# Moving a step's probability transposes into the projection unit ahead of its value products

## The chip, the cores and the metric

The kernel runs on one core of one Trainium2 chip. The metric is the device time of one execution in microseconds, as the median of several. Five engines work side by side, each through its own list of instructions in order: TensorE (PE, matmuls and transposes), VectorE (DVE), ScalarE (ACT), GpSimd (POOL) and SyncE (SP, which here issues all DMAs). They wait for each other through semaphores that the kernel sets and awaits by hand.

## The reference

One step of a one-layer hybrid encoder: 1024 prompt tokens and 8 sequences of 16 new tokens, 1152 tokens of 1024 channels in all. Cut to what matters:

```
h    = layer_norm(x) * (1 + scale) + shift            # adaptive, from silu(c) @ w_ada
q, k, v, g_attn, u, g_pool = split(h @ w_in)          # 1024 -> 512, 128, 128, 512, 512, 512
q, k = rope(q), rope(k)
s    = q . k / 8            # 8 heads on 2 kv heads; a 64-token chunk sees itself and 2 chunks before
m    = max(max(s), sink)
p    = exp(s - m) / (sum(exp(s - m)) + exp(sink - m))
o_a  = p @ v
o_p  = (trailing_mean_w(u) - u) @ w_pool * pool_scale # w = 2, 4, 8, 16 by channel group
y    = concat(o_a * silu(g_attn), o_p * silu(g_pool)) @ w_out
out  = layer_norm(alpha * x + gate * y) * ln_g + ln_b
```

All is float32; the new keys, values and pooling rows are outputs too.

## The kernel before

**Projection units.** The input projection is cut into units of one block of 128 output channels and one of three token ranges of 384. A unit sums 8 channel tiles of the input in one PSUM bank, and each tile takes three matmuls, since weights and inputs are each split into a high and a low part (L585 to L587): 24 matmuls. There are 70 units (list `UNITS`): keys and values, attention gates `ga`, queries `q`, and for each pooling group the inputs `u` and gates `gp`, with short units `z` (one matmul, the pooled group's linear map, L561) and `r` (the residual gate, L564) between. A unit's bank is evacuated by VectorE or ScalarE (`evac_unit`), and three banks rotate.

**Attention steps.** There are 20 steps (`NSTEP`): 16 chunks of 64 prompt queries and 4 pairs of sequences. A step consists of scores on TensorE (L618, L630, L631); a maximum, a negated maximum and a sink difference on VectorE (L1130 to L1133); exponentials on ScalarE (L865, L868); a sum, a reciprocal and a multiplication on VectorE that gives the normalised probabilities `Pb` (L1136 to L1139); transposes of `Pb` on TensorE into `t_ps` (L647 and others in `p_transposes`); copies out of `t_ps`, of the first 128 keys by ScalarE into `PT1` (L856) and of the remaining keys by VectorE into `PT2` and `PT3` (L1116, L1117, L1119); value products on TensorE (L669 to L676, and L685, L690, L697, L700) into `o_ps`; and a multiplication of the mixed output by VectorE (`mix`, L1096, L1101).

**Slots.** The table `SLOTS` puts slot i behind certain units. On every engine slot i works on three steps at once. TensorE does the value products of step i-2, the transposes of step i-1 and the scores of step i (L704 to L710). ScalarE copies the first keys of step i-1 and takes the exponentials of step i; VectorE mixes step i-2, copies the second keys of step i-1 and runs the softmax of step i. Slots 0 to 19 stand behind units 28, 29, 30, 32, 33, 34, 36, 38, 41, 43, 44, 45, 50, 51, 52, 54, 56, 59, 61 and 69, slots 20 and 21 behind the output units 71 and 73. So some slots follow each other with one unit between, others with more.

**The order around it.** The order is written out by hand: each engine runs over the units, evacuates unit n, does further work of that place, and then the slot. On VectorE the pooled mean of a group (`pool_mean`, L1070 to L1077) stands between the evacuation of a `gp` unit and the slot; on ScalarE the cast of the next weight block (`w_high`, L814) stands behind the slot. The scores of step i wait for the exponentials of step i-1, the transposes for the multiplication and for the copies of the step before, the value products for both copies and for the last mix.

**Output phase.** After unit 69 the output projection follows, 18 units of 512 or 256 columns, each 8 channel tiles of three matmuls (L718 to L720), the first two interleaved tile by tile. It waits at its start for the split of the output weights (`wo_high` L874, `wo_low` L1143).

Of the kernel before, what the change touches and what calls it, by code (L numbers as in the profile page):

```python
# [30 lines left out]
ACT = mybir.ActivationFunctionType  # L31
# [15 lines left out]
NQ = 16  # L47
# [87 lines left out]

PLACES = [n for n in range(28, LAST_PROJ) if block_of(n) is not None] + [NU - 1] + [NU + m for m in range(1, 2 * TILES)]
SLOTS = {PLACES[4 * s // 3]: [s] for s in range(NSTEP + 2)}

# [19 lines left out]
def packed(i):  # L160

    return 3 <= i < NQ
# [26 lines left out]
def hybrid_step(nc, x_all, cT_d, bT_d, w_ada, w_in, w_out, w_pool, pscale_d, sinkp_d, sinks_d, kcT, vc, kc_tail, vc_tail,  # L189
# [151 lines left out]
    def cols(c):  # L341
        return slice(CW * c, CW * (c + 1))
# [8 lines left out]
    with block as block:  # L351
# [152 lines left out]
        def _(pe):  # L504
# [47 lines left out]
            def unit(n, slices=range(KT)):  # L552
                kind, j, c = UNITS[n]
                bank = unit_bank(n)
                if slices[0] == 0:
                    wait_bank(n)
                if kind == "z":
                    pe.wait_ge(d_done, GROUPS.index(j) + 1)
                    pe.wait_ge(ld_small, 80)
                    dd = sB if j % 2 == 0 else sA  # L560
                    mm = pe.matmul(bank[:, 0:CW], wp[:, j, :], dd[:, cols(c)], start=True, stop=True)  # L561
                elif kind == "r":
                    pe.wait_ge(ld_brow, 16)
                    mm = pe.matmul(bank[:], ebc[:, j, :], part[:, c, :], start=True, stop=True)  # L564
                else:
                    b = block_of(n)
                    w = b % 2
                    if n == FIRST_UNIT[b] and slices[0] == 0:
                        pe.wait_ge(whi_done, b + 1)
                        pe.wait_ge(wlo_done, b + 1)  # L570
                    if kind == "k":

                        for k in slices:
                            if k % 2 == 0:
                                pe.wait_ge(hhi_done, H_ORDER.index((c, k // 2)) + 1)
                            pe.matmul(bank[:, 0:CW], w_hi[:, w, k, :], h_hi[:, k, cols(c)], start=(k == 0), stop=False)
                            pe.matmul(bank[:, 0:CW], w_lo[:, w, k, :], h_hi[:, k, cols(c)], start=False, stop=False)
                        for k in slices:
                            if k % 2 == 0:
                                pe.wait_ge(hlo_p if (c, k // 2) in POOL_LOW else hlo_v, low_count(c, k // 2))  # L580
                            mm = pe.matmul(bank[:, 0:CW], w_hi[:, w, k, :], h_lo[:, k, cols(c)], start=False, stop=(k == KT - 1))
                    else:
                        for k in slices:
                            hi, lo = h_hi[:, k, cols(c)], h_lo[:, k, cols(c)]
                            pe.matmul(bank[:, 0:CW], w_hi[:, w, k, :], hi, start=(k == 0), stop=False)  # L585
                            pe.matmul(bank[:, 0:CW], w_hi[:, w, k, :], lo, start=False, stop=False)  # L586
                            mm = pe.matmul(bank[:, 0:CW], w_lo[:, w, k, :], hi, start=False, stop=(k == KT - 1))  # L587
                if slices[-1] == KT - 1:
                    mm.then_inc(unit_done, 1)
# [114 lines left out]
            def slot(i):  # L704
                if 0 <= i - 2 < NSTEP:
                    values(i - 2)
                if 0 <= i - 1 < NSTEP:
                    p_transposes(i - 1)
                if i < NSTEP:
                    scores(i)  # L710

# [51 lines left out]
            for k in range(KT):  # L763
                pe.wait_ge(whi_done, NBLK + k + 1)
                pe.wait_ge(wlo_done if k in POOL_WO else wlo_v, wo_low_count(k))
                output((0, 1), k)
            for i in SLOTS.get(NU + 1, []):
                slot(i)
            for m in range(2, len(OUTPUTS)):
                t = OUTPUTS[m][0]  # L770
                if OUTPUTS[m][1] == 0:
                    pe.wait_ge(mhi_done, t + 1)
                    pe.wait_ge(mlo_p, t)
                if m < 3:
                    wait_bank(NU + m)
                else:
                    pe.wait_ge(g_done, m - 2)
                for k in range(KT):
                    output((m,), k)
                for i in SLOTS.get(NU + m, []):  # L780
                    slot(i)

# [2 lines left out]
        def _(act):  # L785
# [30 lines left out]
            def evac_unit(n):  # L816
# [26 lines left out]
                else:  # L843
# [2 lines left out]
                        act.wait_ge(st_u, 32 * 4)  # L846
                    act.activation(gateB[:, j, 512 * c:512 * (c + 1)], proj_ps[:, n % 3, :], ACT.Copy).then_inc(act_free, 1)

            def slot(i):
                if 0 <= i - 1 < NSTEP:  # L850
                    k1, _ = keys_of(i - 1)
                    w = 512 if i - 1 < NQ else 256
                    act.wait_ge(t_done, i)
                    if i >= 2:
                        act.wait_ge(pv_done, i - 1)
                    act.activation(PT1[0:k1, 0:w], t_ps[0:k1, 0, 0:w], ACT.Copy).then_inc(pt1_done, 1)  # L856
                if i < NSTEP:
                    act.wait_ge(max_done, i + 1)
                    if i == 0:
                        act.wait_ge(st_v, 16)  # L860
                    if i >= 2:
                        act.wait_ge(t_done, i - 1)
                        act.wait_ge(p_done, i - 1)
                    nj, nk = (4 if i < NQ else 2), sum(keys_of(i))
                    act.activation(es[:, i % 2, 0:nj], sdl[:, i % 2, 0:nj], ACT.Exp).then_inc(es_done, 1)  # L865
                    for j in range(nj):
                        src = s_ps[:, j // 2, 192 * (j % 2):192 * (j % 2) + nk] if i < NQ else s_ps[:, j, 0:nk]
                        e = act.activation(Pb[:, i % 2, j, 0:nk], src, ACT.Exp, bias=negm[:, i % 2, j:j + 1], scale=SCALE,  # L868
                                           accum_out=rs[:, i % 2, j:j + 1])
                    e.then_inc(exp_done, 1)  # L870
# [48 lines left out]
            after = {7: 4, 11: 5}  # L919
            for n in range(6, NU):  # L920
                b = block_of(n)
                evac_unit(n)
                if n in after:
                    evac_ada(after[n])
                if n == NU - 1:
                    for k in range(1, 6):
                        wo_high(k)
                for i in SLOTS.get(n, []):
                    slot(i)

                if b is not None and LAST_UNIT[b] == n and b + 2 < NBLK:
                    w_high(b + 2)
                if UNITS[n] == ("z", GROUPS[3], 0):
                    mixed_high(0)
                if n == LAST_PROJ:
                    wo_high(0)
            for k in range(6, KT):
                wo_high(k)
            mixed_high(1)
            for m in range(2 * TILES):  # L940
                if m % 2 == 0 and 2 <= m // 2 + 1 < TILES:
                    mixed_high(m // 2 + 1)
                for i in SLOTS.get(NU + m, []):
                    slot(i)
# [3 lines left out]
        def _(dve):  # L948
# [152 lines left out]
                        last = dve.scalar_tensor_tensor(g, o_ps[:, HD * e:HD * (e + 1)].rearrange("p (j t) -> p j t", t=LS), 0.5, g, ALU.mult, ALU.mult)  # L1101
                    last.then_inc(mix_done, 1)

            def slot(i):
                if 0 <= i - 2 < NSTEP:
                    mix(i - 2)
                if 0 <= i - 1 < NSTEP and keys_of(i - 1)[1]:
                    k2 = keys_of(i - 1)[1]
                    w = 512 if i - 1 < NQ else 256
                    if i - 1 >= NQ:  # L1110
                        k2 = P
                    dve.wait_ge(t_done, i)
                    if i >= 2:
                        dve.wait_ge(pv_done, i - 1)
                    if packed(i - 1):
                        dve.tensor_copy(PT2[0:QB, 0:256], t_ps[0:QB, 1, 0:256])  # L1116
                        dve.tensor_copy(PT3[QB:P, :], t_ps[QB:P, 1, 0:256]).then_inc(pt2_done, 1)  # L1117
                    else:
                        dve.tensor_copy(PT2[0:k2, 0:w], t_ps[0:k2, 1, 0:w]).then_inc(pt2_done, 1)  # L1119
                if i < NSTEP:  # L1120
                    b, nk = i % 2, sum(keys_of(i))
                    dve.wait_ge(s_done, i + 1)
# [72 lines left out]
            for n in range(6, NU):  # L1195
                if n == 9:
# [2 lines left out]
                    dve.tensor_scalar(nsp[:], skp[:], -1.0, None, ALU.mult)  # L1199
                    link(dve.tensor_scalar(nss[:], sks[:], -1.0, None, ALU.mult))  # L1200
                kind, j, c = UNITS[n]
                evac_unit(n)
                if kind == "gp" and c == (NCH - 1 if j != GROUPS[3] else 0):
                    pool_mean(j)
# [11 lines left out]
            for m, (t, w0, n) in enumerate(OUTPUTS):  # L1216
                row = 0 if t < TILES - 1 else 1
                w = slice(w0, w0 + n)
                r = yr[:, t % 2, w]
                dve.wait_ge(y_done, m + 1)  # L1220
                if m == 0:
                    dve.wait_ge(act_free, freed_count(unit_index("r", 1, 1))[1])
# [218 lines left out]
```

## Time and profile before

| what | value |
|---|---|
| median of 3 runs | 462.62 us (462.58 to 463.11) |
| profiled execution | 464.38 us, span 462.6 us, mean granted clock 0.986 |
| TensorE matmul | 429.2 us busy, 93% of the span, 2598 matmuls |
| VectorE | 285.5 us busy, 62% |
| ScalarE | 129.9 us busy, 28% |
| GpSimd | 118.4 us busy, 26% |
| DMA | 46.30 MB, mean 100 GB/s |
| three lines of a projection unit (L585 to L587) | 400 matmuls each; 139.2, 135.1 and 135.2 us busy |

The span runs from the first to the last instruction of the profiled execution; the 1.8 us between it and that execution's time lie outside. Busy times of matmuls overlap, as each is pipelined with the next, so what a matmul adds to the path is the distance between two starts. The timelines give start, length, engine, line, operation, output and inputs, and in brackets the idle time of the engine ahead of the instruction and what ended it. In the timeline of TensorE a row with a count stands for that many matmuls from that start on.

### The profile page before, as it was taken

The numbers are of one execution on the slowest core, as the hardware profiler recorded it, in microseconds if no ns is written. First come the engines' busy times: TensorE is split into PE (matmuls) and PEld (weight loads), VectorE is DVE, ScalarE is ACT, GpSimd is POOL, SyncE is SP. The second block draws the span as 40 slices with busy tenths as digits, with TensorE's granted clock in tenths as the row PEclk, the third lists the DMA queues.
The fourth block names the chain that finished last, engine by engine and source line by source line (L and its number), as shares of the span: only waits on it lengthen the run. The fifth ranks groups of instructions, "written<-read, shape, count | busy, mean of one in ns | idle before, by whom it ended". The sixth has DMA issues, their size and how long they took to land.

```text
span 462.6 us, 6622 instructions
## 1 busy us (share of the span) xinstructions
PE 429.2 (93%) x2598; PEld 370.6 (80%) x2598; DVE 285.5 (62%) x541; ACT 129.9 (28%) x307; POOL 118.4 (26%) x83
## 2 busy tenths in 40 slices
PE   3769869999999999999999999999997899999993
PEld 0466859898999999988988888898965678888883
DVE  2596994330126666536755753775449798888875
ACT  1658432122210001533433353343266100000000
POOL 0141334022222210264233122321005243333300
PEclk9979998999999999999999999999999999999998
DMA  8998600324400411201100110120611222222231
GB/s 303 416 419 326 228 0 1 123 106 170 160 15 33 136 47 45 52 6 47 53 2 14 43 47 7 47 51 2 179 49 53 92 91 91 92 91 92 91 116 67
DMA packets 22545, 46.30 MB, mean 100 GB/s; under 512 B 11089, under 2 KB 13649, under 8 KB 21202
## 3 DMA queue, kind: packets, MB, share of 16 engines
q1 hardware_dynamic: 22514, 45.88, 28.2%
q8 instruction: 21, 0.34, 0.3%
q14 instruction: 10, 0.08, 0.1%
HBM read 40.61 MB, written 6.17 MB: 101 GB/s over the span
## 4 chain that ended last, share of the span: by engine, by line
PE 78%; DVE 12%; ACT 4%; issue 3%; DMA 2%; POOL 1%; SPq 0%; DVEq 0%; POOLq 0%
PE proj_ps L585 14%; PE proj_ps L587 14%; PE proj_ps L586 14%; PE proj_ps L718 7%; PE proj_ps L720 7%; PE proj_ps L719 7%; PE t_ps L541 2%; PE s_ps L618 2%; PE t_ps L647 2%; PE s_ps L521 2%; DMA xs<-x_all 2%; DVE wo_lo L1143 2%; DVE xnT L1001 1%; ACT Pb L868 1%; PE proj_ps L561 1%
## 5 line engine op out<-in xcount | busy, mean ns | idle before, releaser
L585 PE MATMUL proj_ps<-h_hi,w_hi 128*128 128x384 f32 x400 | 139.2, 348 | 0.3 <-DVE rt L1036 0.3
L587 PE MATMUL proj_ps<-h_hi,w_lo 128*128 128x384 f32 x400 | 135.2, 338 | 0.0
L586 PE MATMUL proj_ps<-h_lo,w_hi 128*128 128x384 f32 x400 | 135.1, 338 | 0.0
L1271 POOL TENSOR_TENSOR w_lo<-w_raw,w_hi 128x1024 fp32r<-128x1024 f32 x16 | 41.4, 2585 | 154.1 <-ACT w_hi L814 154.1
L585 PEld LDWEIGHTS proj_ps<-h_hi,w_hi 128*128 128x128 f32 x400 | 75.8, 189 | 4.9 <-issue 2.2
L586 PEld LDWEIGHTS proj_ps<-h_lo,w_hi 128*128 128x128 f32 x400 | 75.8, 189 | 0.9
L587 PEld LDWEIGHTS proj_ps<-h_hi,w_lo 128*128 128x128 f32 x400 | 75.6, 189 | 0.0
L718 PE MATMUL proj_ps<-wo_hi,m_hi 128*128 128x512 f32 (+1 forms) x152 | 58.9, 387 | 4.4 <-DVE wo_lo L1143 3.8
L719 PE MATMUL proj_ps<-wo_lo,m_hi 128*128 128x512 f32 (+1 forms) x152 | 58.4, 384 | 0.0
L720 PE MATMUL proj_ps<-wo_hi,m_lo 128*128 128x512 f32 (+1 forms) x152 | 58.4, 384 | 0.0
L1058 DVE SCALAR_TENSOR_TENSOR mixed<-th,proj_ps 128x384 f32<-128x384 f32 x24 | 13.3, 553 | 56.5 <-ACT th L828 56.5
L718 PEld LDWEIGHTS proj_ps<-wo_hi,m_hi 128*128 128x128 f32 x152 | 28.6, 188 | 11.8 <-issue 4.3
L720 PEld LDWEIGHTS proj_ps<-wo_hi,m_lo 128*128 128x128 f32 x152 | 28.6, 188 | 6.2
L1263 POOL TENSOR_TENSOR rstd<-veps,mhalf 128x1 f32<-128x1 f32 x18 | 10.6, 589 | 89.8 <-DVE veps L967 89.8
L719 PEld LDWEIGHTS proj_ps<-wo_lo,m_hi 128*128 128x128 f32 x152 | 28.6, 188 | 6.0
L814 ACT ACTIVATE w_hi<-w_raw 128x1024 fp32r<-128x1024 f32 x18 | 18.9, 1057 | 38.3 <-PE proj_ps L587 33.9
L828 ACT ACTIVATE th<-proj_ps 128x384 f32<-128x384 f32 x24 | 11.8, 492 | 59.9 <-PE proj_ps L587 59.9
L868 ACT ACTIVATE Pb<-s_ps,negm 128x192 f32<-128x192 f32 (+3 forms) x72 | 28.1, 400 | 0.0
L881 ACT ACTIVATE m_hi<-mixed 128x1024 fp32r<-128x1024 f32 x9 | 9.5, 1059 | 62.5 <-PE proj_ps L720 61.7
L1246 DVE SCALAR_TENSOR_TENSOR yr<-yr,rstd,lnB 128x1024 f32<-128x1024 f32 (+1 forms) x10 | 25.8, 2590 | 0.3
L1136 DVE TENSOR_TENSOR den<-rs,es 128x4 f32<-128x4 f32 (+1 forms) x20 | 5.2, 259 | 33.5 <-ACT Pb L868 33.5
L1334 POOL TENSOR_TENSOR m_lo<-mixed,m_hi 128x1024 fp32r<-128x1024 f32 x8 | 23.5, 2935 | 4.1 <-ACT m_hi L881 4.1
(153 smaller groups left out, 605.7 us busy)
## 6 DMA issues: line engine op xcount, KB each, us to landing
w_raw<-w_in SPq DMA_DIRECT2D x18, 512.0 KB, 4.6
wada<-w_ada SPq DMA_DIRECT2D x8, 1024.0 KB, 11.0
xs<-x_all SPq DMA_DIRECT2D x9, 512.0 KB, 8.7
xf<-x_all SPq DMA_DIRECT2D x9, 512.0 KB, 4.0
wada_late<-w_ada SPq DMA_DIRECT2D x2, 2048.0 KB, 7.7
y_out<-yr SPq DMA_DIRECT2D x8, 512.0 KB, 2.9
wo_raw<-w_out SPq DMA_DIRECT2D x4, 512.0 KB, 3.3
wo_rest<-w_out SPq DMA_DIRECT2D x4, 512.0 KB, 9.1
```

The source lines that it names most:

```text
L585: pe.matmul(bank[:, 0:CW], w_hi[:, w, k, :], hi, start=(k == 0), stop=False)
L586: pe.matmul(bank[:, 0:CW], w_hi[:, w, k, :], lo, start=False, stop=False)
L587: mm = pe.matmul(bank[:, 0:CW], w_lo[:, w, k, :], hi, start=False, stop=(k == KT - 1))
L718: pe.matmul(o, m_hi[:, t % 2, k, :], wo_hi[:, k, w], start=(k == 0), stop=False)
L719: pe.matmul(o, m_hi[:, t % 2, k, :], wo_lo[:, k, w], start=False, stop=False)
L720: mm = pe.matmul(o, m_lo[:, t % 2, k, :], wo_hi[:, k, w], start=False, stop=(k == KT - 1))
L814: act.activation(w_hi[:, b % 2], w_raw[:, b % RAW], ACT.Copy).then_inc(whi_done, 1)
L868: e = act.activation(Pb[:, i % 2, j, 0:nk], src, ACT.Exp, bias=negm[:, i % 2, j:j + 1], scale=SCALE, accum_out=rs[:, i % 2, j:j + 1])
L1058: dve.scalar_tensor_tensor(dst, th[:, i % 2, :], 1.0, src, ALU.add, ALU.mult).then_inc(dve_free, 1)
L1246: dve.scalar_tensor_tensor(r[:, w], r[:, w], rstd[:, TILES + t:TILES + t + 1], lnB[:, w], ALU.mult, ALU.add).then_inc(yb_done, 1)
L1271: pool.tensor_tensor(w_lo[:, b % 2], w_raw[:, b % RAW], w_hi[:, b % 2].bitcast(F32), ALU.subtract).then_inc(wlo_done, 1)
L1334: pool.tensor_tensor(m_lo[:, (t + 1) % 2], mixed[:, :, P * (t + 1):P * (t + 2)], m_hi[:, (t + 1) % 2].bitcast(F32), ALU.subtract).then_inc ...
```

## The change

A new table `TRANSPOSED_IN` gives for every step a unit that holds its transposes: the unit behind which slot i stands holds those of step i-2, except for slot 19, whose unit is one matmul long; step 17's transposes go into unit 67, the last projection unit, instead. `T_SLICE = 1` puts them behind the second of the unit's eight channel tiles. The copies of the first keys on ScalarE (`first_keys`) and of the second keys on VectorE (`last_keys`) leave the slot as well and stand ahead of the evacuation of that unit. Steps 18 and 19 go into the output units 71 and 73.

```diff
+TRANSPOSED_IN = {LAST_PROJ if n == NU - 1 else n: s[0] - 2 for n, s in SLOTS.items() if s[0] >= 2}
+T_SLICE = 1
...
                         for k in slices:
+                            if k == T_SLICE + 1 and n in TRANSPOSED_IN:
+                                p_transposes(TRANSPOSED_IN[n])
                             hi, lo = h_hi[:, k, cols(c)], h_lo[:, k, cols(c)]
...
             def slot(i):
                 if 0 <= i - 2 < NSTEP:
                     values(i - 2)
-                if 0 <= i - 1 < NSTEP:
-                    p_transposes(i - 1)
                 if i < NSTEP:
                     scores(i)
...
                 output((0, 1), k)
+                if k == T_SLICE and NU + 1 in TRANSPOSED_IN:
+                    p_transposes(TRANSPOSED_IN[NU + 1])
...
                     output((m,), k)
+                    if k == T_SLICE and NU + m in TRANSPOSED_IN:
+                        p_transposes(TRANSPOSED_IN[NU + m])
...
+            def first_keys(i):
+                k1, _ = keys_of(i)
+                w = 512 if i < NQ else 256
+                act.wait_ge(t_done, i + 1)
+                if i >= 1:
+                    act.wait_ge(pv_done, i)
+                act.activation(PT1[0:k1, 0:w], t_ps[0:k1, 0, 0:w], ACT.Copy).then_inc(pt1_done, 1)
+
             def slot(i):
-                if 0 <= i - 1 < NSTEP:
-                    k1, _ = keys_of(i - 1)
-                    w = 512 if i - 1 < NQ else 256
-                    act.wait_ge(t_done, i)
-                    if i >= 2:
-                        act.wait_ge(pv_done, i - 1)
-                    act.activation(PT1[0:k1, 0:w], t_ps[0:k1, 0, 0:w], ACT.Copy).then_inc(pt1_done, 1)
...
+                if n in TRANSPOSED_IN:
+                    first_keys(TRANSPOSED_IN[n])
                 evac_unit(n)
...
+            def last_keys(i):
+                k2 = keys_of(i)[1]
+                if k2:
...
+                if n in TRANSPOSED_IN:
+                    last_keys(TRANSPOSED_IN[n])
                 evac_unit(n)
...
+                if m == 0 and NU + 1 in TRANSPOSED_IN:
+                    last_keys(TRANSPOSED_IN[NU + 1])
+                elif m > 1 and NU + m in TRANSPOSED_IN:
+                    last_keys(TRANSPOSED_IN[NU + m])
                 dve.wait_ge(y_done, m + 1)
```

The instructions of TensorE around unit 44, before: the end of unit 43, slot 9 and the start of unit 44 (`o_ps` are value products, `t_ps` transposes, `s_ps` scores, `proj_ps` the unit's matmuls).

```order
L671 MATMUL o_ps<-PT_66,Vc 64x128 x2
L673 MATMUL o_ps<-PT_65,Vc 64x128 x2
L676 MATMUL o_ps<-PT_94,Vc 64x128 x2
L647 MATMUL t_ps<-ident,Pb 128x128 x6
L618 MATMUL s_ps<-kT,qP 128x192 x4
L585 MATMUL proj_ps<-h_hi,w_hi 128x384
L586 MATMUL proj_ps<-h_lo,w_hi 128x384
```

The same place of the changed kernel, from slot 9's value products to the third channel tile of unit 44.

```order
L676 MATMUL o_ps<-PT_66,Vc 64x128 x2
L678 MATMUL o_ps<-PT_65,Vc 64x128 x2
L681 MATMUL o_ps<-PT_94,Vc 64x128 x2
L623 MATMUL s_ps<-kT,qP 128x192 x4
L590 MATMUL proj_ps<-h_hi,w_hi 128x384
L591 MATMUL proj_ps<-h_lo,w_hi 128x384
L592 MATMUL proj_ps<-h_hi,w_lo 128x384
L590 MATMUL proj_ps<-h_hi,w_hi 128x384
L591 MATMUL proj_ps<-h_lo,w_hi 128x384
L592 MATMUL proj_ps<-h_hi,w_lo 128x384
L652 MATMUL t_ps<-ident,Pb 128x128 x6
L590 MATMUL proj_ps<-h_hi,w_hi 128x384
```

The transposes have left the slot and stand behind six matmuls of the next unit; value products and scores have become neighbours.

On VectorE, before, from the end of step 9's softmax (the multiplication into `Pb`) over the evacuation of unit 44, a pooled mean (`sA`, `sB`) and the mix (`o_ps`) to the copies of step 9 (`PT`) and the maximum of step 10.

```order
L1139 TENSOR_TENSOR Pb<-Pb,rden 128x768
L1058 SCALAR_TENSOR_TENSOR mixed<-th,proj_ps 128x384
L1070 TENSOR_TENSOR fix<-sA,invc 128x7
L1071 SCALAR_TENSOR_TENSOR sB<-sA,uext 128x1017
L1072 TENSOR_TENSOR sB<-fix,uext 128x7
L1077 SCALAR_TENSOR_TENSOR sB<-sA,uext 128x128
L1096 SCALAR_TENSOR_TENSOR mixed<-o_ps,mixed 128x4x64
L1116 COPY PT_66<-t_ps 64x256
L1117 COPY PT_94<-t_ps 64x256
L1130 TENSOR_REDUCE mxs<-s_ps 128x4
```

The same stretch of VectorE in the changed kernel; the copies in it are those of step 8.

```order
L1153 TENSOR_TENSOR Pb<-Pb,rden 128x768
L1126 COPY PT_66<-t_ps 64x256
L1127 COPY PT_94<-t_ps 64x256
L1070 SCALAR_TENSOR_TENSOR mixed<-th,proj_ps 128x384
L1082 TENSOR_TENSOR fix<-sA,invc 128x7
L1083 SCALAR_TENSOR_TENSOR sB<-sA,uext 128x1017
L1084 TENSOR_TENSOR sB<-fix,uext 128x7
L1089 SCALAR_TENSOR_TENSOR sB<-sA,uext 128x128
L1108 SCALAR_TENSOR_TENSOR mixed<-o_ps,mixed 128x4x64
L1144 TENSOR_REDUCE mxs<-s_ps 128x4
```

The copies of a step now stand directly behind the last multiplication of the following step's softmax, and ahead of the evacuation of the unit that holds the transposes; the softmax in the slot follows the mix without them.

## Rows read from the trace of the kernel before

**Rows 1.** Page, chain that ended last: share of the span by engine.

```profile
PE 78%; DVE 12%; ACT 4%; issue 3%; DMA 2%; POOL 1%; SPq 0%; DVEq 0%; POOLq 0%
```

**Rows 2.** Timeline of TensorE (start us, length us): unit 44 to slot 11.

```profile
256.92 0.44 PE L585 MATMUL proj_ps<-h_hi,w_hi 128*128 128x384 f32 x1
...
261.28 0.44 PE L669 MATMUL o_ps<-PT,Vc 128*64 128x128 f32 x4
...
261.98 0.39 PE L676 MATMUL o_ps<-PT,Vc 128*64 128x128 f32 x4
262.30 0.87 PE L647 MATMUL t_ps<-ident,Pb 128*128 128x128 f32 x6
263.11 0.92 PE L618 MATMUL s_ps<-kT,qP 64*128 64x192 f32 x8
...
268.32 0.44 PE L669 MATMUL o_ps<-PT,Vc 128*64 128x128 f32 x4
```

**Rows 3.** Timeline of TensorE: eight transposes of the values between units 6 and 7.

```profile
80.34 1.04 PE L600 MATMUL t_ps<-ident,vT 128*128 128x128 f32 x8
...
81.39 0.34 PE L586 MATMUL proj_ps<-h_lo,w_hi 128*128 128x384 f32 x1
```

**Rows 4.** Timeline of VectorE: softmax of step 9, slot 10, softmax of step 10.

```profile
260.71 0.96 DVE L1139 TENSOR_TENSOR Pb<-Pb,rden 128x768 f32<-128x768 f32 x1
261.91 0.56 DVE L1058 SCALAR_TENSOR_TENSOR mixed<-th,proj_ps 128x384 f32<-128x384 f32 x1 [0.24 <-ACT th L828]
...
264.32 0.40 DVE L1116 COPY PT<-t_ps 64x256 f32<-64x256 f32 x1
...
265.20 0.96 DVE L1130 TENSOR_REDUCE mxs<-s_ps 128x4 f32<-128x768 f32 x1
...
268.84 0.96 DVE L1139 TENSOR_TENSOR Pb<-Pb,rden 128x768 f32<-128x768 f32 x1
```

**Rows 5.** Timelines of GpSimd, VectorE and TensorE: softmax of step 7, slot 8.

```profile
240.14 1.48 POOL L1297 TENSOR_TENSOR sB<-sA 128x779 f32<-128x779 f32 x1
...
240.24 1.40 DVE L1136 TENSOR_TENSOR den<-rs,es 128x4 f32<-128x4 f32 x1 [1.88 <-ACT Pb L868]
...
241.88 2.10 DVE L1139 TENSOR_TENSOR Pb<-Pb,rden 128x768 f32<-128x768 f32 x1
243.91 1.13 DVE L1063 SCALAR_TENSOR_TENSOR mixed<-proj_ps,psc,mixed 128x384 f32<-128x384 f32 x2
...
242.52 0.44 PE L669 MATMUL o_ps<-PT,Vc 128*64 128x128 f32 x4
...
244.04 0.88 PE L647 MATMUL t_ps<-ident,Pb 128*128 128x128 f32 x6 [0.43 <-DVE Pb L1139]
```

**Rows 6.** Timelines of VectorE and TensorE: behind the softmax of step 15.

```profile
314.76 0.61 DVE L1063 SCALAR_TENSOR_TENSOR mixed<-proj_ps,psc,mixed 128x384 f32<-128x384 f32 x1
...
315.10 0.44 PE L669 MATMUL o_ps<-PT,Vc 128*64 128x128 f32 x4
```

**Rows 7.** Timelines of VectorE and TensorE: end of unit 35's pooled mean, slot 6.

```profile
227.04 0.28 DVE L1077 SCALAR_TENSOR_TENSOR sA<-sB,uext 128x128 f32<-128x128 f32 x1
...
226.50 0.44 PE L669 MATMUL o_ps<-PT,Vc 128*64 128x128 f32 x4
```

**Rows 8.** Timelines of ScalarE and TensorE: slot 2 (units 29 and 30).

```profile
189.72 0.49 ACT L838 ACTIVATE uext<-proj_ps 128x384 f32<-128x384 f32 x1
190.88 0.60 ACT L856 ACTIVATE PT<-t_ps 128x512 f32<-128x512 f32 x1 [0.68 <-PE t_ps L651]
...
189.61 0.65 PE L697 MATMUL o_ps<-PT,Vc 64*64 64x256 f32 x4
```

**Rows 9.** Timelines of VectorE and TensorE: output phase, up to slot 21.

```profile
375.75 0.69 DVE L1234 BATCH_NORM_STATS2 bnst<-yr 128x6 f32<-128x512 f32 x1
...
375.79 0.34 PE L685 MATMUL o_ps<-PT,Vs 128*64 128x64 f32 x4
```

**Rows 10.** Stretches: busy us by engine, granted clock, DMA share, GB/s.

```profile
71.00:74.00 3.00, 3.00 (x11) 3.00 (x11) 2.97 (x5) 0.16 (x1) 2.44 (x1) 0.50 0.00 0
```

More of the change, by code:

```diff
@@ L940, in _ @@
             for m in range(2 * TILES):
+                if NU + m in TRANSPOSED_IN:
+                    first_keys(TRANSPOSED_IN[NU + m])
                 if m % 2 == 0 and 2 <= m // 2 + 1 < TILES:
@@ L1102, in mix @@
                     last.then_inc(mix_done, 1)
[L1104 to L1110, printed above, removed]
+            def last_keys(i):
+                k2 = keys_of(i)[1]
+                if k2:
+                    w = 512 if i < NQ else 256
+                    if i >= NQ:
                         k2 = P
[L1112 to L1115, printed above, removed]
+                    dve.wait_ge(t_done, i + 1)
+                    if i >= 1:
+                        dve.wait_ge(pv_done, i)
+                    if packed(i):
                         dve.tensor_copy(PT2[0:QB, 0:256], t_ps[0:QB, 1, 0:256])
@@ L1119, in slot @@
                         dve.tensor_copy(PT2[0:k2, 0:w], t_ps[0:k2, 1, 0:w]).then_inc(pt2_done, 1)
+            def slot(i):
+                if 0 <= i - 2 < NSTEP:
+                    mix(i - 2)
                 if i < NSTEP:
```

## The prediction

> **What bounds the kernel now.** I read the page first, then the timelines of TensorE, VectorE and ScalarE for the stretch from 178 to 376 us that holds the 20 attention steps, and last the stretches with their granted clock. The page puts 78% of the chain that ended last on TensorE [rows 1], and in the stretch of the steps TensorE hardly ever stands still: the longest waits there are two of transposes for normalised probabilities, the one at 244.04 [rows 5] and one as long like it, and no value product waits for anything. So a change here counts by what it adds to TensorE's own row of instructions, or by a new wait of TensorE. The reader is to see the plain pattern in [rows 2]: a projection unit starts at 256.92, value products at 261.28, transposes at 262.30, scores at 263.11, and the next unit behind them.
>
> **What moves, and its price without waits.** No instruction is added or removed on any engine. Per step, TensorE's six transposes (four in steps 16 to 19; eight or four in the first three) leave the slot, where they stood between value products and scores, and go six matmuls deep into the unit ahead of that step's value products. In the slot, value products to scores take 1.83 us (261.28 to 263.11). The value products alone are four groups; three take 0.70 us (261.28 to 261.98), so four take 0.93 us, and the entry into the transposes costs 0.09 us more (0.32 against 0.23). The pair value products then scores does not occur in before. I bound the change between them by nothing (0) and by twice the 0.09 us that a neighbouring change of tile size costs (0.2), and take 0.1, the row nearest to it. The slot then needs 1.03 us, 0.80 us less. In the unit I go by the eight transposes that stand between two units at 80.34: they and the next unit's first matmul take 1.05 us [rows 3]. Six transposes in [rows 2] take 0.81 us with a change of 0.1 in it, so 0.12 each; the unit's 24 matmuls take 4.36 us with two changes in it, so 0.17 each. Less two transposes (0.22) and a matmul (0.17), six transposes in a unit cost 0.66 us. The move itself thus saves 0.14 us a step, 17 times (steps 1 to 17) 2.4 us; with 0 or 0.2 for the unseen change, 4.1 or 0.7 us.
>
> The Trainium skill has a rule on that unseen change: TensorEngine Tiling (Array Packing), section Key Properties, says that a switch of the tiling mode drains TensorE, and value products (128x64 tiles) and scores (64x128) differ in mode. By the rule the end at 0 falls away and the sum keeps its 0.1 per step; the entry of 0.09 us [rows 2], from 128x64 to 128x128 tiles, agrees with it, and no run so far shows the pair itself.
>
> **The waits that go.** Two transposes that waited 0.43 us for probabilities in the slot (one of the two is in [rows 5]) now stand a unit later: 0.9 us is gone.
>
> **The wait that comes.** It is the copies out of PSUM that decide. Before, VectorE copied a step's second keys right after the transposes, in the same slot. Now these copies stand ahead of the evacuation of the unit that holds the transposes, and so behind the whole softmax of the following step, whose scores were computed in the slot just before. VectorE works strictly in program order in every row here, and the value products wait for the copies. Queued behind them on VectorE are the unit's evacuation and the multiplication by the gate, on TensorE the scores. I follow step 8, whose transposes move into unit 44 (start 256.92). The multiplication that ends step 9's softmax starts at 260.71 and takes 0.96 us [rows 4]; the next VectorE instruction can start 0.07 us before such an end (243.91 against 243.98 [rows 5]), so at 261.60. The two copies take 0.88 us (264.32 to 265.20), to 262.48, and 0.06 us pass until TensorE starts (my estimate, from the 0.06 between an end on VectorE at 243.98 and the transposes that it released at 244.04). TensorE would be there at 261.28 + 0.66 = 261.94. It waits 0.6 us.
>
> All steps the same way, each with the value products' time in before plus 0.66:
> - Steps 3, 8, 11, 12 (their unit follows directly on a slot): 0.6 us each, 2.4.
> - Step 9: unit 44's pooled mean lies on VectorE ahead of step 10's softmax. The gate op moves from 261.91 to 262.6 with the unit; from it to the end of the mix are 2.41 us (to 264.32), so the softmax starts at 265.0 and its multiplication 3.64 us later (265.20 to 268.84), at 268.6; copies done at 270.4, start 270.5. TensorE's unit 45 starts 0.5 us later than before (0.66 more in unit 44, 0.6 of wait, 0.80 less in the slot), so it is there at 268.32 + 0.5 + 0.66 = 269.5: 1.0 us.
> - Steps 5, 14: a pooled unit's evacuation at 314.76 (0.61 us) comes between; copies done at 316.18, start 316.24, against 315.10 + 0.66 [rows 6]: 0.5 us each, 0.9 together.
> - Step 6: VectorE's multiplication at 241.88 takes 2.10 us and its sum before that 1.40 us, while GpSimd runs additions of its own; two evacuations follow and end at 245.04. Copies done at 245.85, start 245.9, against 242.52 + 0.66 = 243.2 [rows 5]: 2.7 us.
> - Steps 4, 13: the pooled mean of unit 35 (of unit 53 likewise) is held by GpSimd until 227.04 and its last piece ends at 227.32; copies done at 228.1, start 228.2, against 226.50 + 0.66 [rows 7]: 1.0 us each, 2.0.
> - Steps 1, 2, 7, 10, 15, 16, 17: a whole unit or the gate rows lie between, or the first steps are short; nothing.
> - Step 0 has only ScalarE's copy, which now stands behind the exponentials of step 1 and a weight cast that ends at 189.72; with 0.60 us for the copy it releases TensorE at 190.38 against 189.61 [rows 8]: 0.8 us, all told (step 1's softmax hangs on a rotary evacuation, so nothing before it comes earlier).
>
> The eleven waits are 2.4 + 1.0 + 0.9 + 2.7 + 2.0 = 9.0 us, with step 0 9.8 us.
>
> **The output phase.** Step 18's transposes go between the first and the last output channels, where TensorE waits for the split of the output weights anyway: 0. If that wait were gone they would cost 0.66 us. Step 19's copy on VectorE now follows the second half of an output row's statistics: that piece starts at 375.75, 0.33 us earlier without the copy ahead of it, ends at 376.1, and the copy releases TensorE at 376.5, against 375.79 now [rows 9]: 0.7 us. No DMA is issued elsewhere; loads that wait for these engines shift with them.
>
> **Sum.** -2.4 - 0.9 + 9.8 + 0.7 = +7.2 us. The profiled execution took 464.38 us for a span of 462.6 us; the 1.8 us around the span stay, so it would be 471.6 with a span of 469.8. The median of the runs before is 462.62, 1.8 us under the profiled one, so the forecast as a median is **469.8 us**.
>
> **Rivals.**
> - *No wait at the value products; the gain is all.* Transposes inside the unit cover the copies, and only -2.4 - 0.9 and the 0.3 us of step 0's own wait stay: 459.0 us. It decides if the copies are done 0.6 us earlier than worked out above, ahead of the unit's end. For it: no value product waits in before. Against it: the order of VectorE, and a softmax that starts as soon as its scores are done and has no idle time that the move could take out. Chance 0.06.
> - *The holds by GpSimd fall elsewhere.* The sum's 1.40 us at step 7 began 0.1 us after GpSimd's piece at 240.14 [rows 5]; with everything shifted, VectorE may slip past. Without the holds step 6 waits 0.3 us, not 2.7, and steps 4 and 13 nothing: 4.4 us less, 465.4 us. For it: so narrow a margin. Against it: both engines hang on the same slot and shift together. Chance 0.2.
> - *The clock falls at the longest new wait.* In the first units, ahead of 70 us, TensorE waited again and again, and from 71 to 74 us it was granted 0.50, its level of 1.2 GHz, and started 11 matmuls in 3 us [rows 10], 6 or 7 fewer than at 0.17 each. Once, that is 1.2 us: 471.0 us. Against it: a single wait of 2.7 us among busy units is far less idle. Chance 0.08.
>
> **How the numbers follow.** The forecast has 0.64, rivals 0.06, 0.2 and 0.08, and 0.02 is left for no difference. The range goes from the case without holds, 465.4, a little lowered for a free change between value products and scores (1.7 us, but hardly with it in full), to the forecast with that change at 0.2 (471.5) or with the clock: 464.8 to 472.0. A difference under 0.2% (0.9 us) is what a measurement of this kernel cannot tell from none. Slower by more than that 0.91, within it 0.03, faster 0.06.
>
> **What would show it.** In the new profile, the waits of TensorE must list value products waiting for VectorE's copies, about 0.6 us in the plain case and the longest, near 2.7 us, at step 6; one value product must wait for ScalarE's copy. The transposes must wait for nothing and take about 0.6 us inside a unit, and the scores must start about 1.0 us after the value products. Softmax chains on VectorE must keep their length. I am wrong if the value products start right behind the unit's last matmul, or if transposes inside a unit cost a microsecond or more.

## The result, and the profile after

The changed kernel is slower: its time is 1.0202 times that of the kernel before, interval 1.0184 to 1.0220. The medians are 472.99 us (four runs, 471.67 to 473.10) against 462.65 us (four runs). The forecast was 469.8 us, 1.6% more. Put on the time before, the ratio gives 472.0 us, the upper end of the range; the plain median lies 1 us beyond it. The slowdown is clear of the noise. The profiled execution took 473.10 us with a span of 471.3 us, against 464.38 us and 462.6 us.

The page of the changed kernel gives busy time by engine, then the shares of the chain that ended last, then the granted clock in 40 slices of the span:

```profile
PE 428.3 (91%) x2598; PEld 371.9 (79%) x2598; DVE 285.2 (61%) x541; ACT 128.9 (27%) x307; POOL 118.4 (25%) x83
...
PE 79%; DVE 9%; issue 4%; ACT 3%; DMA 2%; POOL 1%; SPq 0%; DVEq 0%; ACTq 0%; POOLq 0%
...
PEclk9979998999999999999998999999999999999999
```

TensorE has the same 2598 matmuls and nearly the same share of the chain as in [rows 1]. TensorE, VectorE, ScalarE and GpSimd are busy for what they were, each to 1 us, so the 8.7 us more of span are not added work. Note the 8 in the 22nd slice of the clock, where the kernel before has a 9. The list of TensorE's waits (total, times, longest) names the places:

```profile
PE o_ps L674 <- issue: 8.0, 9, 2.7
PE o_ps L702 <- ACT PT L862: 1.1, 1, 1.1
PE o_ps L674 <- ACT PT L862: 1.0, 1, 1.0
PE o_ps L690 <- issue: 0.6, 1, 0.6
```

L674, L690 and L702 are the first value products of a step. None of them waits for a copy in the kernel before; now twelve do, for 10.7 us in all. "issue" means that the trace names no releaser, so it has to be read from VectorE's timeline. This is TensorE (start, length, and in brackets the wait) at steps 3 to 6, 8, 9 and 11 to 14:

```profile
215.98 0.44 PE L674 MATMUL o_ps<-PT,Vc 128*64 128x128 f32 x4 [0.85 <-issue]
228.08 0.44 PE L674 MATMUL o_ps<-PT,Vc 128*64 128x128 f32 x4 [0.98 <-issue]
236.07 0.44 PE L674 MATMUL o_ps<-PT,Vc 128*64 128x128 f32 x4 [0.37 <-issue]
246.99 0.44 PE L674 MATMUL o_ps<-PT,Vc 128*64 128x128 f32 x4 [2.66 <-issue]
267.07 0.44 PE L674 MATMUL o_ps<-PT,Vc 128*64 128x128 f32 x4 [0.50 <-issue]
275.01 0.44 PE L674 MATMUL o_ps<-PT,Vc 128*64 128x128 f32 x4 [0.97 <-ACT PT L862]
295.47 0.44 PE L674 MATMUL o_ps<-PT,Vc 128*64 128x128 f32 x4 [0.50 <-issue]
303.26 0.44 PE L674 MATMUL o_ps<-PT,Vc 128*64 128x128 f32 x4 [0.82 <-issue]
315.35 0.44 PE L674 MATMUL o_ps<-PT,Vc 128*64 128x128 f32 x4 [0.96 <-issue]
323.33 0.44 PE L674 MATMUL o_ps<-PT,Vc 128*64 128x128 f32 x4 [0.37 <-issue]
```

And this is VectorE of the changed kernel at the longest wait, where [rows 5] had the evacuation (L1063 there) right behind the multiplication and no copy between that and the value products at 242.52:

```profile
241.29 1.43 DVE L1150 TENSOR_TENSOR den<-rs,es 128x4 f32<-128x4 f32 x1 [1.88 <-ACT Pb L876]
...
242.96 2.10 DVE L1153 TENSOR_TENSOR Pb<-Pb,rden 128x768 f32<-128x768 f32 x1
244.99 1.13 DVE L1075 SCALAR_TENSOR_TENSOR mixed<-proj_ps,psc,mixed 128x384 f32<-128x384 f32 x2
246.04 0.40 DVE L1126 COPY PT<-t_ps 64x256 f32<-64x256 f32 x1
246.46 0.43 DVE L1127 COPY PT<-t_ps 64x256 f32<-64x256 f32 x1
```

Beside it GpSimd runs two of its additions:

```profile
241.21 1.49 POOL L1317 TENSOR_TENSOR sB<-sA 128x779 f32<-128x779 f32 x1
242.78 1.47 POOL L1317 TENSOR_TENSOR sA<-sB 128x773 f32<-128x773 f32 x1
```

VectorE's second copy ends at 246.89 and the value products start 0.10 us later, at 246.99. Step 9 shows the same although its row names ScalarE: ScalarE's copy ended at 274.18, VectorE's second copy (274.48, 0.43 us) at 274.91, and TensorE started at 275.01, again 0.10 us behind VectorE.

Behind the longest wait something else happens. By stretches (length, busy time of TensorE, its loads, VectorE, ScalarE, GpSimd, then the granted clock, DMA share and GB/s), the changed kernel shows

```profile
247.40:251.00 3.60, 3.60 (x24) 2.83 (x21) 1.30 (x2) 0.00 (x0) 0.00 (x0) 0.53 0.04 6
251.00:255.00 4.00, 4.00 (x25) 4.00 (x24) 1.71 (x6) 2.87 (x11) 0.59 (x1) 1.00 0.00 0
```

From 247.5 to 250.9 us TensorE has its lower level of 1.2 GHz. Ahead of it stands the 2.66 us wait; nothing else in the steps is as long. The value products of step 7 come 12.62 us after those of step 6 (246.99 to 259.61), where before they came after 11.72 us (242.52 to 254.24) with a transposes' wait of 0.43 us in it. The later row of the changed kernel:

```profile
259.61 0.44 PE L674 MATMUL o_ps<-PT,Vc 128*64 128x128 f32 x4
```

### The profile page after: what moved, and what is told of

The parts are those of the page before. It is cut to its first block, busy times and chain, and to the rows that moved or that the text cites. A ratio compares the mean times of both kernels' runs of the same rounds, so it can differ in the third digit from the quotient of the medians.

```text
span 471.3 us, 6622 instructions
## 1 busy us (share of the span) xinstructions
PE 428.3 (91%) x2598; PEld 371.9 (79%) x2598; DVE 285.2 (61%) x541; ACT 128.9 (27%) x307; POOL 118.4 (25%) x83
## 4 chain that ended last, share of the span: by engine, by line
PE 79%; DVE 9%; issue 4%; ACT 3%; DMA 2%; POOL 1%; SPq 0%; DVEq 0%; ACTq 0%; POOLq 0%
PE proj_ps L590 14%; PE proj_ps L591 14%; PE proj_ps L592 14%; PE proj_ps L721 7%; PE proj_ps L723 6%; PE proj_ps L722 6%; PE s_ps L623 3%; PE t_ps L544 2%; PE s_ps L524 2%; DVE wo_lo L1157 2%; PE t_ps L652 2%; DMA xs<-x_all 2%; PE proj_ps L564 2%; DVE xnT L1013 1%; PE o_ps L674 1%
## 5 line engine op out<-in xcount | busy, mean ns | idle before, releaser
L590 PE MATMUL proj_ps<-h_hi,w_hi 128*128 128x384 f32 x400 | 140.9, 352 | 0.3 <-DVE rt L1048 0.3
L873 ACT ACTIVATE es<-sdl 128x4 f32<-128x4 f32 (+1 forms) x20 | 4.1, 205 | 75.1 <-DVE sdl L1147 71.3
```

## The experiments

All seven start from the changed kernel. The kernel before, timed on the same chips, took 463.40 us (first four) and 463.38 us (last three).

**1. VectorE's copies put back early.** For nine steps the copies stand inside the next softmax, where VectorE waits for ScalarE's exponentials anyway, ahead of the sum. The transposes stay in the unit.

```diff
+IN_GAP = (2, 3, 5, 6, 8, 9, 11, 12, 14)
...
                     dve.tensor_tensor(sdl[:, b, 0:nj], negm[:, b, 0:nj], sink[:, 0:nj], ALU.subtract).then_inc(max_done, 1)
+                    if i - 1 in IN_GAP:
+                        last_keys(i - 1)
                     dve.wait_ge(exp_done, i + 1)
...
-                if n in TRANSPOSED_IN:
+                if n in TRANSPOSED_IN and TRANSPOSED_IN[n] not in IN_GAP:
                     last_keys(TRANSPOSED_IN[n])
```

> Edit: VectorE's copies of the second keys of steps 2, 3, 5, 6, 8, 9, 11, 12 and 14 stand inside the softmax of the following step, in the 1.9 us in which VectorE waits for ScalarE's exponentials, and no longer behind it; the transposes stay inside the units. Theory (the order of VectorE makes the copies late): the value products of steps 3, 5, 6, 8, 11, 12 and 14 wait no more (0.85, 0.37, 2.66, 0.50, 0.50, 0.82, 0.37 us in the changed kernel, 6.1 us together), step 9 goes on waiting for ScalarE (0.97), steps 0, 4 and 13 as before the edit; with the long wait the clock's fall behind it goes too (about 1.5 us): 465 to 467 us against 473.0 of the changed kernel. Rival (the copies are late because the transposes are, or because a copy out of that bank is slow there): the waits stay and the following softmax is longer by the copies, 473 to 478 us.

Measured: 464.76 us, ratio 1.0020 (1.0009 to 1.0030), a little better than expected. TensorE's waits for copies are down to

```profile
PE o_ps L675 <- issue: 1.9, 2, 1.0
...
PE o_ps L703 <- ACT PT L863: 1.1, 1, 1.1
PE o_ps L675 <- ACT PT L863: 0.8, 1, 0.8
PE o_ps L691 <- issue: 0.6, 1, 0.6
```

which are steps 4 and 13 (left as they were), step 0, step 9 and step 19. On VectorE, step 8's copies (L1127, L1128) fill the gap ahead of the sum of step 9, whose wait falls from 1.88 to 0.49 us:

```profile
258.07 0.42 DVE L1127 COPY PT<-t_ps 64x256 f32<-64x256 f32 x1 [0.53 <-PE t_ps L653]
258.50 0.43 DVE L1128 COPY PT<-t_ps 64x256 f32<-64x256 f32 x1
259.42 0.16 DVE L1153 TENSOR_TENSOR den<-rs,es 128x4 f32<-128x4 f32 x1 [0.49 <-ACT Pb L877]
```

So it was the place of the copies on VectorE that cost the time, not the transposes in the unit. Step 9 still waits 0.75 us, now truly for ScalarE: its copy stands behind a weight cast (L822, 267.20, 1.07 us), runs from 268.15 for 0.60 us, and TensorE starts 0.06 us later, at 268.81. Under the first queue lay a second one, which only showed when the first was gone.

**2. Transposes one channel tile earlier.** If they came too late in the unit for the copies, three matmuls would shorten the waits.

```diff
-T_SLICE = 1
+T_SLICE = 0
```

> Edit: the transposes stand behind the first channel tile of the unit and not behind the second, 0.5 us earlier. Theory (the copies stand behind the following softmax): the copies start when they did, all waits of the value products stay within 0.1 us, 472.0 to 473.5 us. Rival (the transposes come too late in the unit for the copies): each of the eleven waits loses up to 0.5 us, 467 to 469 us.

Measured: 472.33 us, ratio 1.0188 (1.0173 to 1.0204), an interval that overlaps the changed kernel's. The ten waits above are the same to 0.02 us, the longest 2.66 us again, and the clock is at 0.50 behind it again; the waits of steps 0 and 19 fall by 0.08 and 0.05 us. The clock's stretch:

```profile
247.10:250.50 3.40, 3.40 (x23) 2.63 (x20) 0.93 (x2) 0.00 (x0) 0.00 (x0) 0.50 0.04 7
```

So the time at which the transposes are done does not decide these ten waits, and the rival falls.

**3. Step 6 alone mended.** As in experiment 1, for one step: does the clock's fall hang on that wait?

```diff
+IN_GAP = (6,)
```

> Edit: only the copies of step 6 stand inside the following softmax. Theory (the clock fell because of the 2.66 us wait of step 6's value products): that wait goes and no stretch behind it is granted the lower level, 2.6 + 1.5 us less: 468.5 to 469.3 us. Rival (the clock's fall around 248 us has another cause): the wait goes but the fall stays somewhere near, 470.0 to 470.6 us.

Measured: 468.32 us, ratio 1.0106 (1.0087 to 1.0124). The nine "issue" waits of the changed kernel's L674 (here L675) become eight, and the longest is 1.0 us:

```profile
PE o_ps L675 <- issue: 5.3, 8, 1.0
```

No stretch of the steps is at the lower clock any more, and step 6 to step 7 takes 11.05 us (244.91 to 255.96) where the changed kernel took 12.62 us. The two rows, and the stretch between them with its granted clock of 1.00:

```profile
244.91 0.44 PE L675 MATMUL o_ps<-PT,Vc 128*64 128x128 f32 x4
...
255.96 0.44 PE L675 MATMUL o_ps<-PT,Vc 128*64 128x128 f32 x4
...
244.90:256.00 11.10, 11.10 (x81) 10.41 (x80) 6.17 (x13) 4.38 (x14) 4.51 (x3) 1.00 0.13 27
```

In the trace the mend is worth 2.7 us of wait and 1.57 us of clock, 4.3 us together; the ratios differ by 4.4 us. So the fall hangs on the 2.66 us wait; the other waits, of up to 1.1 us, bring none without it. Whether it would come from that wait alone, without the shorter ones ahead of it, no run shows.

**4. Only steps that were to wait for nothing.** Steps 1, 7, 10, 15, 16 and 17 are moved, the others stand in the slot as before.

```diff
+MOVED = (1, 7, 10, 15, 16, 17)
-TRANSPOSED_IN = {LAST_PROJ if n == NU - 1 else n: s[0] - 2 for n, s in SLOTS.items() if s[0] >= 2}
+TRANSPOSED_IN = {LAST_PROJ if n == NU - 1 else n: s[0] - 2 for n, s in SLOTS.items() if s[0] - 2 in MOVED}
...
+                if 0 <= i - 1 < NSTEP and i - 1 not in MOVED:
+                    p_transposes(i - 1)
...
+                if 0 <= i - 1 < NSTEP and i - 1 not in MOVED:
+                    first_keys(i - 1)
...
+                if 0 <= i - 1 < NSTEP and i - 1 not in MOVED:
+                    last_keys(i - 1)
```

> Edit: only the transposes of steps 1, 7, 10, 15, 16 and 17, whose value products did not wait in the changed kernel, stand inside a unit; all others stand in the slot as in the kernel before. Theory (the move alone saves about 0.1 us a step, and the price is all in the waits): two waits of transposes for probabilities (steps 7 and 10, 0.45 to 0.5 us each) go and six moves save 0.5 us, 461.0 to 461.6 us against 462.65 before. Rival (a transpose inside a unit costs by itself, as the saving summed to less than forecast): 462.3 us or more.

Measured: 462.09 us, ratio 0.9965 (0.9951 to 0.9979), 1.6 us faster than the kernel before. No value product waits and the clock stays up. In the trace, counted from the first scores of step 0, the gain is 1.2 us. Steps 1, 15, 16 and 17, which had no wait to lose, give 0.5 us of it, so the move by itself is a small gain. Steps 7 and 10, whose transposes had waited, give the other 0.7 us, somewhat less than expected: a pooled map (L565) ahead of step 10's transposes now waits 0.17 us for VectorE.

**5. The hold at step 6 taken away.** GpSimd does one group of its window sums behind a weight split in place of ahead of it; nothing else changes.

```diff
-                if b >= 12 and (b % 2 == 0):
+                if b >= 12 and (b % 2 == 0) and s != 1:
                     window_sums(s, 0)
                 w_low(b)
+                if b >= 12 and (b % 2 == 0) and s == 1:
+                    window_sums(s, 0)
```

> Edit: in the changed kernel, GpSimd's first part of the second pooling group's window sums stands behind the split of the following weight block, so that no addition of GpSimd runs during step 7's softmax; copies and transposes stay where the change put them. Theory (2.4 of the 2.66 us at step 6 are VectorE's two operations held by GpSimd): step 6's wait falls to 0.2 to 0.5 us, the clock does not fall there, 468.5 to 469.5 us, less whatever the sums hold at their new place. Rival (the wait is the two pooled evacuations and the copies alone): it stays over 2 us.

Measured: 469.37 us, ratio 1.0116 (1.0095 to 1.0138). VectorE's sum and multiplication in step 7, and then TensorE's value products of step 6 and of step 8:

```profile
241.53 0.16 DVE L1150 TENSOR_TENSOR den<-rs,es 128x4 f32<-128x4 f32 x1 [1.88 <-ACT Pb L876]
...
241.94 0.96 DVE L1153 TENSOR_TENSOR Pb<-Pb,rden 128x768 f32<-128x768 f32 x1
...
244.82 0.44 PE L674 MATMUL o_ps<-PT,Vc 128*64 128x128 f32 x4 [0.26 <-issue]
...
263.65 0.44 PE L674 MATMUL o_ps<-PT,Vc 128*64 128x128 f32 x4 [0.81 <-issue]
```

The sum takes 0.16 us in place of 1.43, the multiplication 0.96 in place of 2.10, the wait 0.26 in place of 2.66, and the clock stays up. The sums that GpSimd now does later lengthen step 8's wait from 0.50 to 0.81 us. The hold by GpSimd is shown: same instructions, same order on VectorE and TensorE, only GpSimd's work elsewhere in its order.

**6. Every copy ahead of what held it.** Experiment 1, and steps 4 and 13 copy inside the pooled mean; ScalarE's first copies stand ahead of the weight cast, step 0's ahead of step 1's exponentials.

```diff
+IN_MEAN = {3: 4, 1: 13}
+EARLY_FIRST = [n for n in TRANSPOSED_IN if n < LAST_PROJ and n - 1 in SLOTS]
...
-                if n in TRANSPOSED_IN:
+                if n in TRANSPOSED_IN and n not in EARLY_FIRST:
                     first_keys(TRANSPOSED_IN[n])
...
+                if n == 29:
+                    first_keys(0)
                 for i in SLOTS.get(n, []):
                     slot(i)
+                if n in SLOTS and n + 1 in EARLY_FIRST and n != 29:
+                    first_keys(TRANSPOSED_IN[n + 1])
                 if b is not None and LAST_UNIT[b] == n and b + 2 < NBLK:
                     w_high(b + 2)
...
+                if g in IN_MEAN:
+                    last_keys(IN_MEAN[g])
...
-                if n in TRANSPOSED_IN:
+                if n in TRANSPOSED_IN and TRANSPOSED_IN[n] not in IN_GAP and TRANSPOSED_IN[n] not in IN_MEAN.values():
                     last_keys(TRANSPOSED_IN[n])
```

> Edit: besides VectorE's copies inside the softmax as in the first experiment, those of steps 4 and 13 stand inside the pooled mean ahead of the piece that GpSimd holds, and ScalarE's first copies stand ahead of the weight cast (of step 0 ahead of step 1's exponentials). Theory (all of the loss is copies that stand too late on their engines): the four waits that the first experiment left (1.09, 0.98, 0.75 and 0.97 us) go, and of TensorE's new waits only the one of the output phase (0.6) stays: 3.8 us less than the first experiment, 0.990 to 0.994 of the kernel before. Rival (the copies only shift the softmax, whose length then comes back as waits of the transposes or of the next step's copies): 0.998 or more.

Measured: 459.88 us, ratio 0.9920 (0.9903 to 0.9937), span 458.3 us. One of the twelve waits is left, that of step 19:

```profile
371.56 0.34 PE L693 MATMUL o_ps<-PT,Vs 128*64 128x64 f32 x4 [0.49 <-issue]
```

With the transposes where the change put them and the copies where TensorE needs them, the kernel is 3.7 us faster than before (0.8%).

**7. Step 19 back in the slot.** Experiment 6, with the last step's transposes and copies in the slot, as in the kernel before.

```diff
-TRANSPOSED_IN = {LAST_PROJ if n == NU - 1 else n: s[0] - 2 for n, s in SLOTS.items() if s[0] >= 2}
+TRANSPOSED_IN = {LAST_PROJ if n == NU - 1 else n: s[0] - 2 for n, s in SLOTS.items() if 2 <= s[0] < NSTEP + 1}
+IN_SLOT = (NSTEP - 1,)
...
+                if i - 1 in IN_SLOT:
+                    p_transposes(i - 1)
...
+                if i - 1 in IN_SLOT:
+                    first_keys(i - 1)
...
+                if i - 1 in IN_SLOT:
+                    last_keys(i - 1)
```

> Edit: as the experiment with all copies moved, and the transposes of the last step (19) stand in the slot as in the kernel before. Theory (in the output phase step 19's copy waits for VectorE's statistics): the wait of step 19's value products (0.6 us) goes, the transposes in the slot cost under 0.1 us more: 0.4 to 0.7 us less than with all copies moved, 0.989 to 0.993 of the kernel before. Rival (the wait there is the transposes' place and VectorE would have been late anyway): no difference.

Measured: 458.74 us, ratio 0.9899 (0.9882 to 0.9916), span 458.2 us. No value product waits. That this beats the kernel before and the changed one is clear; what the last edit adds is not, since its interval overlaps that of experiment 6. Counted from the first scores (177.97 us in experiment 6, 178.39 us here) to the end of the span it is 0.5 us, as expected.

## Where the prediction held and where it missed

The mechanism held: TensorE waits at the value products for copies that stand behind the next softmax on VectorE, longest at step 6, and step 0 waits for ScalarE. The sum came out too small: the ten waits were under-sized, the saving of the move over-sized, and a rival that I had thought unlikely came on top. That the time still lies in the range, at its very end, is in part luck: the range allowed for the clock's fall (471.0 us), but not for holds by GpSimd at steps 3 and 12 on top of it. To set the trace against the forecast I count from the first scores of step 0, which start 0.61 us earlier in the changed kernel (178.05 against 178.66) though nothing ahead of them differs; in the seven experiments they start between 177.77 and 178.69. From there to the end the change costs 8.7 + 0.6 = 9.3 us, where the forecast was 7.2 us.

- **The move itself, -2.4 us: about -2.0 us.** The price of a slot and of six transposes in a unit was right. At step 10, which waits for nothing, the timeline of the changed kernel reads:

```profile
284.13 0.82 PE L652 MATMUL t_ps<-ident,Pb 128*128 128x128 f32 x6
284.71 0.42 PE L590 MATMUL proj_ps<-h_hi,w_hi 128*128 128x384 f32 x1
284.97 0.34 PE L591 MATMUL proj_ps<-h_lo,w_hi 128*128 128x384 f32 x1
...
288.01 0.44 PE L674 MATMUL o_ps<-PT,Vc 128*64 128x128 f32 x4
...
288.71 0.39 PE L681 MATMUL o_ps<-PT,Vc 128*64 128x128 f32 x4
289.03 0.92 PE L623 MATMUL s_ps<-kT,qP 64*128 64x192 f32 x8
```

  From the transposes to the second matmul behind them are 0.84 us, 0.67 more than a matmul's 0.17 (predicted 0.66). Value products to scores are 1.02 us (predicted 1.03). The change that no row of before showed, value products to scores, is 288.71 to 289.03: 0.32 us against the groups' 0.22, so 0.10, as taken. The Trainium skill's rule that a switch of the tiling mode drains TensorE (TensorEngine Tiling (Array Packing), Key Properties) agrees with that row. Steps 1, 10, 15, 16 and 17 give 0.15, 0.16, 0.08, 0.13 and 0.10 us, 0.12 on average; step 2, with eight transposes, gives nothing (0.01 us lost), so 16 steps give 2.0 us, where the forecast counted 17 at 0.14. (Its working takes 0.22 us for two transposes where its own 0.12 each makes 0.24; the starts in the changed kernel, 0.11 us apart from 284.13 on, bear out the 0.22.)
- **Transposes' waits, -0.9 us: about -1.2 us.** Both are gone, and their starts show 0.5 us each. A third stood at step 13's transposes of before (0.16 us), although no row names it: from the value products to them were 1.18 us (296.06 to 297.24) and not 1.02. The two were not the longest waits up to 376 us, as the prediction's first paragraph has it: at the start of the output phase TensorE waited up to 1.40 us for the split output weights, in both kernels. That changes no term.
- **The ten new waits at VectorE's copies, 9.0 us: 9.7 us.** (The prediction calls them eleven, but its list has ten; step 0's is the eleventh. Its 0.9 for steps 5 and 14 is two of 0.48, so 1.0; the trace has about 0.44 each.) As recorded they add up to 8.98, but a recorded wait begins at the modelled end of the last matmul, 0.34 us after its start, while without a wait value products start 0.27 us after it (287.74 to 288.01). Each wait thus moves its step by 0.07 us more than its row says. By that measure steps 4, 5, 6, 8, 9, 11, 13 and 14 are within 0.1 us of their terms. Steps 3 and 12 are not: 0.9 us each against 0.6. I gave them step 8's plain chain, but there is a hold in theirs. This is VectorE in step 13's softmax, ahead of step 12's copies, and GpSimd beside it, in the changed kernel:

```profile
298.45 0.49 DVE L1146 SCALAR_TENSOR_TENSOR negm<-mxs,nsp 128x4 f32<-128x4 f32 x1
...
297.89 1.03 POOL L1317 TENSOR_TENSOR sB<-sA 128x505 f32<-128x505 f32 x1
```

  The little operation takes 0.16 us elsewhere; here it ends at 298.94, with GpSimd's piece (298.92). The same operation is held in step 4's softmax, ahead of step 3's copies (211.15, 0.51 us). The trace of before shows both holds, at 212.07 and 292.83 (0.68 and 0.90 us). The step that failed is "all steps the same way", which put steps 3 and 12 with step 8.
- **Step 0, 0.8 us: 0.7 us. Step 19, 0.7 us: 0.7 us.** Step 0 waits 1.10 us for ScalarE's copy and, from the first scores, comes 0.69 us later (11.64 against 10.95 us). At step 19 the copy (383.92, 0.41 us) stands behind half a row's statistics, as worked out, and TensorE starts at 384.43.
- **The clock, rival of 0.08: 1.6 us.** It came about, on top of the forecast. Its price, 1.2 us, was 0.4 us too low; what failed was the reason against it, that one wait of 2.7 us among busy units is far less idle than the stretch of [rows 10]. Experiments 3 and 5 take that wait away in two ways, and each time the fall goes with it.
- **The other rivals.** No wait at all: refuted, though experiment 6 shows that its 459.0 us was a fair price for a kernel almost without such waits (459.88 us). Holds that fall elsewhere: they did not; VectorE's sum in step 7 began 0.08 us after GpSimd's piece (241.21), where [rows 5] had 0.10.

The terms together: -2.0 - 1.2 + 9.7 + 0.7 + 0.7 + 1.6 = 9.5 us, against 9.3 us in the trace. What stays open is why the clock falls behind this wait: the runs show only that it does so with it, in two kernels, and not without it, in two more that keep the other waits.

## What to carry to other kernels

A producer's instructions can move for nearly nothing while its consumer's copy, moved along with them, lands behind a whole chain of another engine: follow each moved instruction on every in-order queue, and place the copy by when its reader needs it. Count each step with its own chain, holds by GpSimd included, not with that of a typical step. After the first queue is mended, look for the second under it, here ScalarE's copy behind a weight cast.

## What the chip showed that was not expected

- One wait of 2.66 us of TensorE, with busy units on both sides, was followed by 3.4 us at the lower clock, which cost 1.57 us more (the changed kernel against experiment 3).
- VectorE operations with two inputs in SBUF that began while GpSimd ran an addition there were held, even one on 128x4 elements: 1.43 against 0.16 us, 2.10 against 0.96 us, shown by experiment 5. The Trainium skill (SBUF — State Buffer, SBUF: two separate sides) tells of a port pair that VectorE and GpSimd share and that one of them holds for a whole instruction; the rows agree: the small operation ends at 242.72 with GpSimd's piece (242.70), and the multiplication, begun 0.18 us behind the start of the next piece, ends 0.81 us behind that piece's end (245.06 against 244.25). The copies out of PSUM were not held: in the changed kernel step 9's took 0.41 and 0.43 us while GpSimd's weight split ran (273.77, 2.58 us).
